# Streaming f32 weights into a hybrid encoder layer: two 1 MB tiles fetched by one 2 MB transfer

## The chip, the cores and the metric

The kernel runs on the 8 cores of one Trainium2 chip, two cores for each 64-token chunk of the sequence. No core talks to another. The metric is the device time of the slowest core in microseconds (us). Every core reads its own full copy of the weights it needs from memory, 304 tiles of 128 rows by 2048 float32 values (1 MB each), and computes in float32.

## The reference

One layer (DEPTH = 1) on x of 256 tokens by 2048 features:

```python
h = _rms(x, norm1_g[l])
proj = h @ w_in[l]          # q, k, v of mixer A; q, k, v of mixer B; bg, cg, xc of mixer C
out_a = _chunked_relpos_attention(qa, ka, va, a_rel_bias[l])
ob = _differential_attention(qb1, qb2, kb1, kb2, vb, lam)
out_b = (_rms(ob, b_subln_g[l]) * (1.0 - lambda_init)).reshape(B, S, B_V_WIDTH)
out_c = _short_gated_conv(bg, cg, xc, c_conv_w[l])
gates = jax.nn.sigmoid(h @ w_gate[l] + b_gate[l])
x = x + (g_a * out_a + g_b * out_b + g_c * out_c) @ w_o[l]
h2 = _rms(x, norm2_g[l])
x = x + jnp.square(jax.nn.relu(h2 @ w_mlp1[l])) @ w_mlp2[l]
```

Almost all bytes are the matrices w_in, w_gate, w_o, w_mlp1 and w_mlp2. A core needs its 64 own rows of x against most of them, and 256 rows of keys against the key columns.

## The kernel before

**The list of loads.** `weight_loads` returns LOADS, 304 entries (kind, i, k), numbered n = 0 to 303, and the host lays the tiles out in memory in just this order. Four pairs of matrices come first (i = 0 to 3), each as 8 groups of three tiles: `("own", i, 2j)`, `("keys", i, j)`, `("own", i, 2j+1)`. So the keys tiles are n = 1, 4, 7, ... within a pair, and a pair has 24 tiles. Behind pair 1 stand 16 tiles of the solo matrix c_g; behind pair 3 all other solo matrices, x_c first (n = 112 to 127), then g_c, v_b, b_g, v_a0, o0, v_a1, o1 and the MLP (up and down, n = 208 to 303).

**The ring.** The tiles go into `raw`, a ring of RING = 8 slots of 1 MB. SyncE (its queue is SPq in the rows) issues one DMA for each tile, with `raw_full[n % 8]` as its semaphore. Ahead of load n it waits until tile n-8 has been used: `wait_for_slot` waits on `own_done` (TensorE has finished with an own or solo tile) or on `split_lo` (VectorE has made the low part of a keys tile). SyncE issues in order, so a load that waits holds back all behind it. The last tile (n = 303) is cut into two halves with semaphores of their own.

**TensorE.** `own_step` multiplies a tile by the 64 own rows (8 matmuls, line L366), `window_step` does the 256-row product of a keys tile in three passes (12 matmuls, L391 to L393) from w_hi and w_lo, which ScalarE (L703) and VectorE (L961) make from the raw tile. In a pair the order in each group is own 2j, own 2j+1, window 2j, window 2j+1. In c_g and x_c each two tiles also get two `halo_step`s (L380), and the slots of both tiles are given up only behind these. In g_c to o0 small products for the attentions (`mix_h`, L478 to L480) run beside the steps. From o1 on there is little beside the own steps. `arrived` names the semaphore and the count that TensorE or ScalarE waits for.

**Other transfers** are x, constants, a copy of the core's own rows of x (behind load 14), and the position biases (`load_rel`, behind load 38, rows of 1 KB), all on SyncE.

Of the kernel before, what the change touches and what calls it, by code (L numbers as in the profile page):

```python
# [25 lines left out]
CHUNK, HD, P = 64, 128, 128  # L26
# [44 lines left out]
def build_trunk(nc, t):  # L71
# [5 lines left out]
    D = t["xw"].shape[1]  # L77
    HALF = D // 2
# [7 lines left out]
    SCALE = HD ** -0.5  # L86
    LAMBDA_INIT = 0.8 - 0.6 * math.exp(-0.3 * 0)
    RING = 8
    SPLIT = 2
    weights = t["weights"]  # L90

# [17 lines left out]
    with ctx:  # L109
# [3 lines left out]
        def sem(name):  # L113
            return ctx.enter_context(nc.semaphore(name))

        raw = sb("raw", [P, RING, D])

# [79 lines left out]
            acc_of[f"down{f}"] = acc_of["o1"]  # L197


        raw_full = [sem(f"raw_full{i}") for i in range(RING)]  # L200
        last_full = sem("last_full")
        x_in = [sem(f"x_in{i}") for i in range(4)]
        first_in, consts_in = sem("first_in"), sem("consts_in")
        gateb_in, x_own_in, rel_in = sem("gateb_in"), sem("x_own_in"), sem("rel_in")
# [65 lines left out]

        def arrived(kind, i, k):
            n = LOADS.index((kind, i, k))
            return raw_full[n % RING], 16 * (n // RING + 1)

        def consumed(kind, i, k):
            return own_done, CONSUMED.index((kind, i, k)) + 1
# [24 lines left out]
        @block.sync  # L301
        def _(sp):
            def wait_for_slot(n):

                kind, i, k = LOADS[n - RING]
                if kind == "keys":
                    sp.wait_ge(*split_done(i, 2 * k + 1))
                else:
                    sp.wait_ge(*consumed(kind, i, k))

            def row_pair(ap, i):
                return ap[i * ROW_STEP:i * ROW_STEP + 2, :]

            def load_gate_biases():
                for g in range(3):
                    sp.dma_start(row_pair(bias_rows, g),
                                 t["b_gate"][0, g * D:(g + 1) * D].rearrange("(h n) -> h n", h=2)) \
                        .then_inc(gateb_in, 16)

            def copy_own_x():  # L320
                for i in range(4):
                    sp.wait_ge(x_in[i], 16)
                for h in range(2):
                    sp.dma_start(x_own[h * CHUNK:(h + 1) * CHUNK, :], x[CHUNK:P, NB - 1, h * HALF:(h + 1) * HALF]) \
                        .then_inc(x_own_in, 16)

            def load_rel():

                for h in range(2):
                    sp.dma_start(rel[h * CHUNK:(h + 1) * CHUNK, :, :],  # L330
                                 bass.AP(t["rel_ext"].tensor, h * MH * EXT + CHUNK + 1,
                                         [[1, CHUNK], [EXT, MH], [1, WINDOW]])).then_inc(rel_in, 16)

            xw = t["xw"].rearrange("(b p) d -> p b d", p=P)
            sp.dma_start(first[:, :], t["first"]).then_inc(first_in, 16)
            for i in range(4):
                cols = slice(i * N, (i + 1) * N)
                sp.dma_start(x[:, :, cols], xw[:, :, cols]).then_inc(x_in[i], 16)
            for n, at in enumerate(LOADS):
                if n >= RING:  # L340
                    wait_for_slot(n)
                rows, slot, full = weights[n * P:(n + 1) * P, :], raw[:, n % RING, :], raw_full[n % RING]
                if n < len(LOADS) - 1:
                    sp.dma_start(slot, rows).then_inc(full, 16)  # L344
                else:

                    sp.dma_start(slot[:, 0:HALF], rows[:, 0:HALF]).then_inc(full, 16)
                    sp.dma_start(slot[:, HALF:D], rows[:, HALF:D]).then_inc(last_full, 16)
                if at == ("own", 0, 3):
                    sp.dma_start(consts[:, :], t["consts"]).then_inc(consts_in, 16)  # L350
                elif at == ("own", 0, 9):
                    load_gate_biases()
                    copy_own_x()
                elif at == ("own", 1, 9):
                    load_rel()
            sp.wait_ge(result_done, 1)
            sp.dma_start(t["out"], result).then_inc(stored, 16)
            sp.wait_ge(stored, 16)

        @block.tensor  # L360
        def _(pe):
# [256 lines left out]
            def stream(name):  # L618
                for k in range(steps(name, KT)):
                    solo_side(name, k)  # L620
                    if k == 0:
                        wait_for_accumulator(name)

                    if k == 0 and name in ("o0", "o1"):
                        pe.wait_ge(*read_of("mixT", ("o0", "o1").index(name)))
                    elif k % (KT // 2) == 0 and name == "up0":
                        pe.wait_ge(*read_of("h2T", k // (KT // 2)))
                    elif k % (KT // 2) == 0 and name.startswith("down"):
                        pe.wait_ge(*read_of("hidT", 2 * int(name[-1]) + k // (KT // 2)))
                    if name in HALF_LOADS:  # L630
                        if k % 2 == 0:
                            pe.wait_ge(*arrived("solo", name, k // 2))
                        elif name == SOLO[-1] and k == KT - 1:
                            pe.wait_ge(last_full, 16)
                        moving = raw[:, slot_of("solo", name, k // 2), (k % 2) * HALF:(k % 2 + 1) * HALF]
                    else:
                        pe.wait_ge(*arrived("solo", name, k))
                        moving = raw[:, slot_of("solo", name, k), :]
                    first, last = k == 0, k == steps(name, KT) - 1
                    if name in VALUES:  # L640
                        done = value_step(name, k, moving, 4)
                    elif name.startswith("down"):
                        f = int(name[-1])
                        done = own_step(acc_of[name], hidT[f % 2][:, TURNED[k], :], moving, f == 0 and first,
                                        f == QUARTERS - 1 and last, cols=1)
                    elif name.startswith("up"):
                        done = own_step(acc_of[name], h2T[:, TURNED[k], :], moving, first, last)
                    elif name in ("o0", "o1"):
                        tile = TURNED[k + KT // 2 if name == "o1" else k]
                        done = own_step(acc_of[name], own_T[:, tile, :], moving, name == "o0" and first,  # L650
                                        name == "o1" and last)
                    else:
                        done = own_step(acc_of[name], own_T[:, k, :], moving, first, last)
                    if name in WITH_HALO:
                        if k % 2 == 1:
                            halo_step(name, k - 1).then_inc(own_done, 1)
                            halo_step(name, k).then_inc(own_done, 1)
                    elif name not in HALF_LOADS or k % 2 == 1:
                        done.then_inc(own_done, 1)
                    if name in ROUNDS:  # L660
                        for j in MIX_H_AT[name].get(k, ()):
                            mix_h(ROUNDS[name], j)
# [661 lines left out]
def weight_tile(load, w_in, w_gate, w_o, w_mlp1, w_mlp2):  # L1324

    kind, i, k = load
    d = w_o.shape[0]
    half, turned = d // 2, turned_tiles(d // P)

    def tile(w, k, col):  # L1330
        return w[k * P:(k + 1) * P, col:col + d]

    def two_tiles(w, row):
        return w[row:row + 2 * P].reshape(2, P, half).swapaxes(0, 1).reshape(P, d)

    if kind == "own":
        return tile(*((w_in, k, 3 * d), (w_gate, k, d), (w_in, k, 0), (w_gate, k, 0))[i])
    if kind == "keys":
        col = (4 * d, 4 * d + half, d, d + half)[i]
        return two_tiles(w_in[:, col:col + half], 2 * k * P)  # L1340
    if i == "g_c":
        return tile(w_gate, k, 2 * d)
    if i in ("v_b", "b_g", "c_g", "x_c"):
        return tile(w_in, k, ("v_b", "b_g", "c_g", "x_c").index(i) * d + 5 * d)
    if i in ("v_a0", "v_a1"):

        w = w_in[:, 2 * d:3 * d].reshape(d, 2, 2, half // 2)[:, :, int(i[-1])]
        return two_tiles(w[2 * k * P:2 * (k + 1) * P].reshape(2 * P, half), 0)
    if i in ("o0", "o1"):
        return tile(w_o, turned[k + len(turned) // 2 if i == "o1" else k], 0)  # L1350
    f = int(i[-1])
    if i.startswith("up"):
        return tile(w_mlp1, turned[k], f * d)
    return two_tiles(w_mlp2, f * d + turned[2 * k] * P)
# [60 lines left out]
```

## Time and profile before

| | us |
|---|---|
| median of 3 runs | 986.34 |
| all runs | 986.05, 986.34, 1077.74 |
| profiled execution, its own time | 987.16 |
| its span (slowest core, core 5) | 985.6 |
| spans of the 8 cores | 976.2 to 985.6 |

Read it so: the time is that of the slowest core; the profiled execution is 1.56 us longer than the span of its slowest core, and 0.82 us over the median. The third run of 1077.74 is the chip's disturbed state and is not compared. All rows below are of core 5. Bytes are in MB of 10^6, so a tile of "1024.0 KB" has 1.0486 MB.

### The profile page before, as it was taken

The page shows a single profiled execution, that of the slowest core. Times are in us where ns is not written, and L with a number is a line of the kernel's source. Part 1 is how long each engine was busy: PE and PEld are TensorE (multiplying, and loading weights), DVE is VectorE, ACT ScalarE, POOL GpSimd, SP SyncE. Part 2 cuts the span into 40 slices and gives each one's busy share as a digit, 9 for nine tenths or more (in the row PEclk, how much of TensorE's full clock was granted, in tenths as well). Part 3 has the DMA queues.
Part 4 walks back from the last instruction along what each step waited for, and adds up shares of the span by engine and source line. Part 5 has one row for each costly group of instructions (what it writes and reads, how often), then busy time and mean ns, then how long its engine had stood idle before and what let it go on. Part 6 is the DMA issues. An engine that isn't in the chain of part 4 may idle for free.

```text
span 985.6 us, 11089 instructions; the slowest of 8 cores (976.2 to 985.6 us)
## 1 busy us (share of the span) xinstructions
PE 838.0 (85%) x4300; PEld 410.5 (42%) x4300; DVE 156.4 (16%) x208; ACT 199.0 (20%) x444; POOL 33.3 (3%) x20
## 2 busy tenths in 40 slices
PE   3999998999999999999999999987666667665666
PEld 1656565434556565234555458462112122121121
DVE  2242321203332213112111112011000000000000
ACT  2241732422425523512121011000000000000000
POOL 0000100200000100100040000000000000000000
PEclk9999999999999999999999999999999999999999
DMA  8999999999999999889999999999999999999996
GB/s 270 335 318 339 339 290 346 342 342 326 339 341 340 335 332 330 280 277 322 343 342 337 334 343 332 338 342 336 341 339 341 341 330 346 340 339 337 345 338 214
DMA packets 46719, 323.96 MB, mean 329 GB/s; under 512 B 5062, under 2 KB 6214, under 8 KB 7884
## 3 DMA queue, kind: packets, MB, share of 16 engines
q1 hardware_dynamic: 46668, 323.25, 97.8%
q8 instruction: 36, 0.59, 0.2%
q14 instruction: 15, 0.12, 0.0%
HBM read 322.44 MB, written 0.26 MB: 327 GB/s over the span
## 4 chain that ended last, share of the span: by engine, by line
PE 48%; DMA 48%; SPq 2%; ACT 1%; issue 1%; DVE 0%; ACTq 0%; DVEq 0%
DMA raw<-weights_dram 48%; PE acc_own L366 16%; PE acc_win L366 6%; PE acc_win L494 4%; PE acc_win L391 4%; PE acc_win L392 3%; PE acc_win L393 3%; PE acc_win L380 3%; PE side L478 2%; PE side L479 2%; PE side L480 2%; PE side L404 1%; SPq L344 1%; PE side L452 1%; PE side L505 1%
## 5 line engine op out<-in xcount | busy, mean ns | idle before, releaser
L366 PE MATMUL acc_own<-raw,own_h 128*64 128x512 f32 x896 | 212.8, 610 | 14.8 <-DMA raw<-weights_dram 11.8
L366 PE MATMUL acc_win<-raw,kT 128*64 128x512 f32 x512 | 125.9, 609 | 65.7 <-DMA raw<-weights_dram 65.2
L366 PEld LDWEIGHTS acc_own<-raw,own_h 128*64 128x64 f32 x896 | 60.7, 138 | 131.8 <-issue 130.1
L961 DVE TENSOR_TENSOR w_lo<-raw,w_hi 128x1024 fp32r<-128x1024 f32 x64 | 77.9, 1225 | 220.4 <-ACT w_hi L703 207.5
L703 ACT ACTIVATE w_hi<-raw 128x1024 fp32r<-128x1024 f32 x64 | 67.0, 1055 | 191.3 <-DMA raw<-weights_dram 113.3
L391 PE MATMUL acc_win<-w_hi,hT_hi 128*128 128x512 f32 x256 | 103.5, 404 | 0.0
L392 PE MATMUL acc_win<-w_hi,hT_lo 128*128 128x512 f32 x256 | 100.0, 390 | 0.0
L393 PE MATMUL acc_win<-w_lo,hT_hi 128*128 128x512 f32 x256 | 99.9, 390 | 0.0
L366 PEld LDWEIGHTS acc_win<-raw,kT 128*64 128x64 f32 x512 | 36.5, 137 | 149.5 <-issue 149.5
L366 PE MATMUL acc_own<-raw,kT 128*64 128x512 f32 x256 | 62.0, 601 | 37.7 <-DMA raw<-weights_dram 37.7
L366 PE MATMUL acc_win<-raw,own_h 128*64 128x512 f32 x256 | 60.2, 610 | 6.7 <-DMA raw<-weights_dram 4.6
L391 PEld LDWEIGHTS acc_win<-w_hi,hT_hi 128*128 128x128 f32 x256 | 48.1, 188 | 35.9 <-issue 26.8
L393 PEld LDWEIGHTS acc_win<-w_lo,hT_hi 128*128 128x128 f32 x256 | 48.0, 188 | 10.4
L392 PEld LDWEIGHTS acc_win<-w_hi,hT_lo 128*128 128x128 f32 x256 | 48.2, 188 | 9.0
L366 PEld LDWEIGHTS acc_own<-raw,kT 128*64 128x64 f32 x256 | 18.3, 136 | 80.1 <-issue 80.1
L1261 DVE TENSOR_TENSOR kT<-acc_win,kT 128x512 f32<-128x512 f32 x1 | 0.7, 692 | 286.6 <-PE acc_win L366 286.6
L478 PE MATMUL side<-w_hi,hT_hi 128*128 128x512 f32 x96 | 40.0, 417 | 0.0
L479 PE MATMUL side<-w_hi,hT_lo 128*128 128x512 f32 x96 | 37.7, 392 | 0.0
L480 PE MATMUL side<-w_lo,hT_hi 128*128 128x512 f32 x96 | 37.4, 389 | 0.0
L366 PEld LDWEIGHTS acc_win<-raw,own_h 128*64 128x64 f32 x256 | 18.0, 139 | 42.3 <-issue 42.3
L380 PE MATMUL acc_win<-raw,own_h 128*32 128x512 f32 x256 | 30.8, 598 | 0.0
L478 PEld LDWEIGHTS side<-w_hi,hT_hi 128*128 128x128 f32 x96 | 18.0, 187 | 19.9 <-issue 16.7
(135 smaller groups left out, 497.3 us busy)
## 6 DMA issues: line engine op xcount, KB each, us to landing
raw<-weights_dram SPq DMA_DIRECT2D x303, 1024.0 KB, 21.1
x<-xw_dram SPq DMA_DIRECT2D x4, 512.0 KB, 9.1
wide<-rel_ext_dram SPq DMA_DIRECT2D x2, 512.0 KB, 21.1
raw<-weights_dram SPq DMA_DIRECT2D x2, 512.0 KB, 19.9
x_own<-x SPq DMA_DIRECT2D x2, 256.0 KB, 19.7
consts<-consts_dram SPq DMA_DIRECT2D x1, 384.0 KB, 22.8
out_dram<-kT SPq DMA_DIRECT2D x1, 256.0 KB, 2.6
first<-first_dram SPq DMA_DIRECT2D x1, 109.0 KB, 2.2
```

The source lines that it names most:

```text
L344: sp.dma_start(slot, rows).then_inc(full, 16)
L366: done = nc.tensor.matmul(acc[h * CHUNK:(h + 1) * CHUNK, c * N:(c + 1) * N], stationary, moving[:, (h * cols + c) * N:(h * cols + c + 1) * N],
L380: done = nc.tensor.matmul(acc_halo[name][j * HALO:(j + 1) * HALO, :], own_h[:, k, 0:HALO], moving[:, j * N:(j + 1) * N], start=(k == 0), s ...
L391: nc.tensor.matmul(o, hT_hi[:, k, tokens], w_hi[:, r, cols], start=(k == 0), stop=False)
L392: nc.tensor.matmul(o, hT_lo[:, k, tokens], w_hi[:, r, cols], start=False, stop=False)
L393: done = nc.tensor.matmul(o, hT_hi[:, k, tokens], w_lo[:, r, cols], start=False, stop=(k == KT - 1))
L478: nc.tensor.matmul(o, h_hi[:, b, tile], pT_hi[:, heads, b, :], start=(b == 0), stop=False)
L479: nc.tensor.matmul(o, h_lo[:, b, tile], pT_hi[:, heads, b, :], start=False, stop=False)
L480: done = nc.tensor.matmul(o, h_hi[:, b, tile], pT_lo[:, heads, b, :], start=False, stop=(b == NB - 1))
L494: done = nc.tensor.matmul(acc[h * CHUNK:(h + 1) * CHUNK, m * width:(m + 1) * width], mixed(k)[:, (2 * m + h) * CHUNK:(2 * m + h + 1) * CHU ...
L703: nc.scalar.activation(w_hi[:, n % SPLIT, :], raw[:, slot_of("keys", i, k // 2), (k % 2) * HALF:(k % 2 + 1) * HALF], ACT.Copy).then_inc(sp ...
L961: nc.vector.tensor_tensor(w_lo[:, n % SPLIT, :], raw[:, slot_of("keys", i, k // 2), (k % 2) * HALF:(k % 2 + 1) * HALF], w_hi[:, n % SPLIT, ...
```

## The change

The host lays two following tiles side by side in memory: row p of pair m holds row p of tile 2m and row p of tile 2m+1, 4096 float32 values or 16 KB. SyncE issues one DMA for both, into the two neighbouring slots, behind both slots' waits. There are four full semaphores in place of eight, and whoever waits for either tile waits for the whole pair. The last pair is loaded as one tile and two halves. The transfers that stood between two loads of one pair (the copy of own rows behind load 14, the position biases behind load 38) now stand behind the pair.

```diff
@@ raw_full
-        raw_full = [sem(f"raw_full{i}") for i in range(RING)]
-        last_full = sem("last_full")
+        raw_full = [sem(f"raw_full{i}") for i in range(FULLS)]      # FULLS = RING // 2
+        half_full = [sem(f"half_full{i}") for i in range(2)]
@@ arrived
-            return raw_full[n % RING], 16 * (n // RING + 1)
+            if n == len(LOADS) - 1:
+                return half_full[0], 16
+            return raw_full[n // 2 % FULLS], 16 * (n // RING + 1)
@@ SyncE
-                if n >= RING:
-                    wait_for_slot(n)
-                rows, slot, full = weights[n * P:(n + 1) * P, :], raw[:, n % RING, :], raw_full[n % RING]
-                if n < len(LOADS) - 1:
-                    sp.dma_start(slot, rows).then_inc(full, 16)
...
+                if n % 2 == 0:
+                    if n >= RING:
+                        wait_for_slot(n)
+                        wait_for_slot(n + 1)
+                    rows, slot, full = slice(n // 2 * P, (n // 2 + 1) * P), n % RING, raw_full[n // 2 % FULLS]
+                    if n < len(LOADS) - 2:
+                        sp.dma_start(raw[:, slot:slot + 2, :],
+                                     weights[rows, :].rearrange("p (a n) -> p a n", a=2)).then_inc(full, 16)
+                    else:
+
+                        sp.dma_start(raw[:, slot, :], weights[rows, 0:D]).then_inc(full, 16)
...
```

SyncE's queue from load 6 to load 15. Before; own_done and split_lo are the two kinds of release, 128x2048 is one tile:

```order
L344 DMA raw<-weights_dram 128x2048 x2
L344 DMA raw<-weights_dram 128x2048 [waits own_done]
L344 DMA raw<-weights_dram 128x2048 [waits split_lo]
L344 DMA raw<-weights_dram 128x2048 [waits own_done] x2
L344 DMA raw<-weights_dram 128x2048 [waits split_lo]
L344 DMA raw<-weights_dram 128x2048 [waits own_done] x2
L316 DMA wide<-b_gate_dram 2x1024 x3
L324 DMA x_own<-x 64x1024 [waits x_in0,x_in1,x_in2,x_in3]
L324 DMA x_own<-x 64x1024
L344 DMA raw<-weights_dram 128x2048 [waits split_lo]
```

The same stretch with the change:

```order
L349 DMA raw<-weights_dram 128x4096
L349 DMA raw<-weights_dram 128x4096 [waits own_done,split_lo]
L349 DMA raw<-weights_dram 128x4096 [waits own_done]
L349 DMA raw<-weights_dram 128x4096 [waits split_lo,own_done]
L349 DMA raw<-weights_dram 128x4096 [waits own_done,split_lo]
L319 DMA wide<-b_gate_dram 2x1024 x3
L327 DMA x_own<-x 64x1024 [waits x_in0,x_in1,x_in2,x_in3]
```

Each load now waits for two releases, in two of three cases one by TensorE and one by VectorE; load 15 has moved ahead of the gate biases and the copy of x.

TensorE at the beginning of pair 3, the steps on tiles 88 (own 3,0) and 90 (own 3,1). Before:

```order
L366 MATMUL acc_own<-raw,own_h 64x512 [waits own_read,raw_full0]
L366 MATMUL acc_own<-raw,own_h 64x512 x3
L366 MATMUL acc_own<-raw,own_h 64x512 [waits raw_full2]
L366 MATMUL acc_own<-raw,own_h 64x512 x3
L391 MATMUL acc_win<-w_hi,hT_hi 128x512 [waits win_read_act,win_read_dve,split_lo]
```

With the change:

```order
L374 MATMUL acc_own<-raw,own_h 64x512 [waits own_read,raw_full0]
L374 MATMUL acc_own<-raw,own_h 64x512 x3
L374 MATMUL acc_own<-raw,own_h 64x512 [waits raw_full1]
L374 MATMUL acc_own<-raw,own_h 64x512 x3
L399 MATMUL acc_win<-w_hi,hT_hi 128x512 [waits win_read_act,win_read_dve,split_lo]
```

TensorE's own work and order are the same; only what the second step waits for has changed, from tile 90 to tiles 90 and 91 together.

## Rows read from the trace of the kernel before

**Rows 1.** The page, parts 1 and 2: busy time, and the span in 40 slices.

```profile
PE 838.0 (85%) x4300; PEld 410.5 (42%) x4300; DVE 156.4 (16%) x208; ACT 199.0 (20%) x444; POOL 33.3 (3%) x20
...
DMA  8999999999999999889999999999999999999996
GB/s 270 335 318 339 339 290 346 342 342 326 339 341 340 335 332 330 280 277 322 343 342 337 334 343 332 338 342 336 341 339 341 341 330 346 340 339 337 345 338 214
DMA packets 46719, 323.96 MB, mean 329 GB/s; under 512 B 5062, under 2 KB 6214, under 8 KB 7884
```

**Rows 2.** Stretches: time, engines busy (instructions), clock, share of the DMA engines, GB/s.

```profile
10.00:20.00 10.00, 5.48 (x16) 1.88 (x14) 2.56 (x8) 3.56 (x6) 0.00 (x0) 1.00 1.03 364
...
300.00:390.00 90.00, 89.21 (x395) 53.88 (x394) 24.70 (x22) 36.84 (x92) 4.54 (x2) 1.00 1.00 334
390.00:450.00 60.00, 58.11 (x334) 18.25 (x332) 15.09 (x17) 25.09 (x71) 2.90 (x1) 0.97 0.89 287
450.00:500.00 50.00, 50.00 (x222) 25.93 (x222) 6.62 (x10) 7.21 (x16) 0.00 (x0) 1.00 1.00 334
...
700.00:800.00 100.00, 64.47 (x274) 19.75 (x272) 0.00 (x0) 4.62 (x6) 0.00 (x0) 1.00 1.00 340
```

**Rows 3.** The same of cores 1 and 2, lowest and highest of the eight.

```profile
700.00:800.00 100.00, 64.96 (x276) 19.83 (x272) 0.00 (x0) 4.62 (x6) 0.00 (x0) 1.00 1.00 336
700.00:800.00 100.00, 64.39 (x272) 19.74 (x272) 0.00 (x0) 4.62 (x6) 0.00 (x0) 1.00 1.00 341
```

**Rows 4.** Waits, and SyncE's own: total us, times, longest.

```profile
PE acc_win L366 <- DMA raw<-weights_dram: 69.8, 64, 2.0
PE acc_own L366 <- DMA raw<-weights_dram: 49.5, 41, 3.1
SPq L309 <- PE acc_own L366: 376.5, 104, 8.2
```

**Rows 5.** Chain of waits in order of time: start, us, what.

```profile
265.69 18.45 DMA raw<-weights_dram
...
286.29 22.44 DMA raw<-weights_dram
311.19 3.65 PE acc_own L366 x16
...
406.54 4.77 ACT keys L775 x16
...
524.93 19.57 DMA raw<-weights_dram
...
956.65 21.38 DMA raw<-weights_dram
978.16 3.67 PE acc_win L366 x16
```

**Rows 6.** TensorE at 156 and 704 us (idle, releaser); L366's waits, 670 to 975 us.

```profile
156.58 3.46 PE L366 MATMUL acc_own<-raw,own_h 128*64 128x512 f32 x8 [3.07 <-DMA raw<-weights_dram]
...
704.29 1.94 PE L366 MATMUL acc_win<-raw,kT 128*64 128x512 f32 x8 [1.09 <-DMA raw<-weights_dram]
...
  DMA raw<-weights_dram: 106.4, 93
```

**Rows 7.** Loads 90 and 91: issued at 293.9 and 294.5 us; landing after issue.

```profile
L344 SPq DMA_DIRECT2D raw<-weights_dram x1: 328/328/328, 293.9 to 293.9; - x1
DMA to landing us min/median/max: 18.3/18.3/18.3
...
L344 SPq DMA_DIRECT2D raw<-weights_dram x1: 331/331/331, 294.5 to 294.5; - x1
DMA to landing us min/median/max: 21.1/21.1/21.1
```

**Rows 8.** Loads issued at 402, 501 to 504, and 700 to 950 us, likewise.

```profile
L344 SPq DMA_DIRECT2D raw<-weights_dram x2: 328/328/328, 402.3 to 403.1; - x2
DMA to landing us min/median/max: 8.1/9.5/10.9
...
L344 SPq DMA_DIRECT2D raw<-weights_dram x2: 327/328/328, 501.1 to 503.6; - x2
DMA to landing us min/median/max: 7.9/8.2/8.4
...
L344 SPq DMA_DIRECT2D raw<-weights_dram x80: 327/328/328, 700.4 to 947.3; - x80
DMA to landing us min/median/max: 20.8/22.8/24.1
```

More of the change, by code:

```diff
@@ L88, in build_trunk @@
     RING = 8
+    FULLS = RING // 2
     SPLIT = 2
@@ L339, in _ @@
             for n, at in enumerate(LOADS):
-                if n >= RING:
-                    wait_for_slot(n)
-                rows, slot, full = weights[n * P:(n + 1) * P, :], raw[:, n % RING, :], raw_full[n % RING]
-                if n < len(LOADS) - 1:
-                    sp.dma_start(slot, rows).then_inc(full, 16)
-                else:
-                    sp.dma_start(slot[:, 0:HALF], rows[:, 0:HALF]).then_inc(full, 16)
-                    sp.dma_start(slot[:, HALF:D], rows[:, HALF:D]).then_inc(last_full, 16)
+                if n % 2 == 0:
[8 more added lines that the diff above has]
+                        sp.dma_start(raw[:, slot, :], weights[rows, 0:D]).then_inc(full, 16)
+                        for h in range(2):
+                            sp.dma_start(raw[:, slot + 1, h * HALF:(h + 1) * HALF],
+                                         weights[rows, D + h * HALF:D + (h + 1) * HALF]).then_inc(half_full[h], 16)
                 if at == ("own", 0, 3):
@@ L633, in stream @@
                         elif name == SOLO[-1] and k == KT - 1:
-                            pe.wait_ge(last_full, 16)
+                            pe.wait_ge(half_full[1], 16)
                         moving = raw[:, slot_of("solo", name, k // 2), (k % 2) * HALF:(k % 2 + 1) * HALF]
@@ L1385 @@
         w2_part = w2[:, :, part].reshape(d_ff, 2 * n)
-        weights.append(np.empty((len(order) * P, d), np.float32))
+        weights.append(np.empty((len(order) // 2 * P, 2 * d), np.float32))
         for j, load in enumerate(order):
-            weights[part][j * P:(j + 1) * P] = weight_tile(load, w_in, w_gate, w_o, w_mlp1, w2_part)
+            weights[part][j // 2 * P:(j // 2 + 1) * P, j % 2 * d:(j % 2 + 1) * d] = weight_tile(load, w_in, w_gate, w_o, w_mlp1, w2_part)
     norm_gains = np.concatenate([norm1_g, norm2_g]).reshape(2 * d // P, P).T
```

## The prediction

> **What bounds the kernel now.** I read the page first, then stretches of it, then who waits for whom, then the chain. The page's DMA row is 9 in 36 of its 40 slices, while TensorE is busy 85% [rows 1]: the weight stream is the first suspect. Where nothing else disturbs it, it moves 340 GB/s with its engines' share at 1.00 [rows 2]; a tile of 1.0486 MB then takes 3.08 us. All 323.96 MB [rows 1] at that rate are 953 us, which leaves 33 us of the span of 985.6 us for start, end and stretches in which the stream is slower. The plainest of these is 390 to 450 us: share 0.89, 287 GB/s [rows 2], so 60 x (340 - 287) / 340 = 9.4 us lost. There the ring is full and SyncE has no slot to load into, because TensorE is slow.
>
> The chain says who leads when. Up to 311 us it changes between loads (the last two from 265.69 and 286.29 us) and steps of TensorE, from 311 to 525 us through TensorE's steps (and a stay of 4.77 us with ScalarE at 406 us), and from 524.93 us to 978 us through loads again, each link a load of some 20 us and one own step, to the last steps at 978.16 us [rows 5]. TensorE's waits for weights, 69.8 and 49.5 us [rows 4], lie nearly all behind 670 us (106.4 us in 93 waits up to 975 us [rows 6]), about one per tile: at 704.29 us it waited 1.09 us, and used the tile in 1.94 us [rows 6]. So there are three parts: the stream and TensorE about level, TensorE leads (311 to 525 us), the stream leads. An added delay counts if it moves TensorE's start of the middle part, the stream's restart at its end, or the stream's rate in the outer parts.
>
> SyncE waits for slots nearly all the time (376.5 us for own steps alone [rows 4]). That is a full queue: in the last part a load lands 22.8 us after its issue [rows 8], or 7.4 tiles. The latency of one transfer is hidden behind seven others.
>
> **Part 1, fewer and larger transfers.** 303 whole-tile issues become 151 of two tiles; the data packets of 8 KB become half as many of 16 KB, if one row makes one packet. SyncE's issue time (0.33 us each [rows 7]) was waiting time anyway: zero. Completion and start-up of a transfer are covered by the queue, 22.8 us deep [rows 8]: zero in the outer parts. What remains is the rate. With the engines' share at 1.00 [rows 2], each 8 KB takes 16 x 8192 / 340 = 385 ns of an engine, and the trace does not split that into a fixed part and bytes. Nearest rows: in the same 100 us the eight cores, which move the same packets, run at 336 to 341 GB/s [rows 3]; and there is a stretch of 364 GB/s at the start [rows 2]. The stream can thus go faster with 8 KB packets, so something other than the packets holds it at 340, and a saving per packet would show only in part. I bound the rate by the cores' scatter, up 1% (some 650 us are led by the stream, 453 behind 525 us and 200 of the first 311, which gives 6.5 us, and 9 us if nearly all were) and down 0.5% (plus 5 us), since nothing in dropping packets adds work for an engine, and take minus 2 us.
>
> The Trainium skill bears on this twice. "DMA: Bandwidth & Descriptors", section Bandwidth, has a fit of 2.0 us per transfer plus its bytes at 436 GB/s, and asks for at least 1 MiB in one; by that fit two tiles cost 8.8 us apart and 6.8 together, which over 151 pairs would be 300 us saved if transfers went one by one. The trace disagrees about the premise: a tile takes 3.08 us here, less than the fit's 4.4, since the next ones are already queued. "HBM Reference", section Specifications, gives 716 GB/s to the two cores of a pair, 358 each; our 340 is 95% of that, and by this rule the packets' size should hardly matter.
>
> **Part 2, the pair lands as one, at the start of TensorE's part.** An even-numbered tile is now there only when the odd one behind it is. This counts where TensorE is near the stream's front just before it takes the lead. At the start of pair 3 the two own steps on tiles 88 and 90 begin at 311.19 us and take 3.65 us, so tile 90 is done at 314.84 us [rows 5]. Tile 90 landed at 293.9 + 18.3 = 312.2 us, tile 91 at 294.5 + 21.1 = 315.6 us [rows 7]. With the change the step on tile 90 starts at 315.6 and ends 1.94 us later [rows 6], 317.6 us: TensorE is 2.8 us late, and behind this point it has work without a pause. Lateness from earlier places adds nothing: at 156.58 us TensorE waited 3.07 us for tile 41 [rows 6], the odd one of its pair, so it lands as before and swallows up to 3 us. After that the same 2 to 3 us come up at other even tiles of pair 2, but they do not add to the bound at tile 90, which is the later of the two. Bounds: 0 (the queue happens to stand 3 us further forward) and 3.3 us, the interval between two tiles. I take 2.8.
>
> **Part 3, a slot freed alone is no longer used alone, where the stream runs dry.** In 390 to 450 us the stream restarts when slots are freed. The halo steps free two slots 0.8 us apart (loads issued at 402.3 and 403.1 us [rows 8]), and they are an even-odd pair, so the pair's load starts 0.8 us later than its first tile did. It is not paid for every pair, since TensorE leads there and the slots are full of tiles that wait for it; what counts is the stream's position when it goes over to full load near 448 us: 0.8 us. At 501.1 and 503.6 us [rows 8] the queue is shallow again, 7.9 us to landing against 8.1 for a load into an almost empty queue, and the slots come 2.5 us apart. A gap there costs up to 2.5 us; since the tile before was still under way I take 0.1, so 0.9 us for this part, bounds 0 and 3.3.
>
> **Part 4, the loads in the outer parts.** In the last part TensorE uses a pair in two steps, 3.9 us [rows 6], after it has landed; of the ring's 8 x 3.08 = 24.6 us, 20.7 are left between issue and landing, where there were 22.8 [rows 8]. Nothing starves at that depth: zero. In pairs 0 to 3 the first slot of a pair can lie idle until the next group frees the second, and a group is three tiles, 9.2 us; loads landed there 18.3 to 21.1 us after issue [rows 7], so 9 to 12 us are left, three tiles and more: zero again. At the very end the last tile is still loaded in halves, so the 3.67 us from 978.16 us [rows 5] stay: zero. The first step of all begins one tile later (3 us), which the wait at 156 us swallows.
>
> **Sum.** 987.16 (profiled) - 2 + 2.8 + 0.9 + 0 = 988.9 us; the median stood 0.8 us under the profiled time, so 988.1, and I say 988 us. A measurement here can tell about 2% from nothing, that is under 966.6 or over 1006.1 us.
>
> **Rivals.**
> (a) *Packets do cost the engines time.* Then halving them raises the rate. For it speaks that 364 GB/s are possible [rows 2] and that the share is 1.00, for an engine limit; against it, that all cores stop at 336 to 341. With 1 to 1.5% more, 986.3 + 3.7 - 9.5 to 14 = 976 to 981 us; to pass the 2% it needs 2.5% more rate, 349 GB/s: 966 us.
> (b) *The ring of four starves the stream.* Four slots of 2 MB are only as good as seven tiles, less what TensorE holds. Place: 300 to 525 us and the pair groups, where the first slot of every third pair waits a whole group. It decides from the point at which TensorE holds a landed pair longer than 24.6 - 6.2 - 3 = 15.4 us (3 us to start a transfer into an empty queue: the 8 us of rows 8 less one tile and what is under way). If each of the some 15 pairs in 300 to 390 and 450 to 500 us opens a gap of 1.5 us more, 22 us are added: 1010 us, slower. Against it: in these stretches TensorE leads, so most gaps cost nothing, and the share was 1.00 in 300 to 390 and 450 to 500 us [rows 2].
> (c) *Longer rows suit the memory worse.* Each engine now reads twice as long from one place; if two cores of a pair get in each other's way more, 1 to 1.5% of rate is lost: 996 to 1006 us. No row speaks for it.
> (d) *The rows are still cut at 8 KB*, so that nothing changes but the waits: 986.3 + 3.7 = 990 us, inside the forecast's range.
>
> **Chances.** The forecast with (d), 983 to 996 us: 0.68. (a) within 2%, 967 to 983: 0.14; (a) beyond: 0.04. (c) and a mild (b), 996 to 1006: 0.09; (b) in full: 0.05. The range 977 to 1000 takes in the bounds of parts 1 to 3 (987 - 9 to 987 + 5 + 6.6) and leaves out about 0.15. Faster by over 2%: 0.04; within: 0.91; slower: 0.05.
>
> **What the profile after would show.** Packets of the stream: some 19,000 fewer if the rows go as 16 KB. Rate at 700 to 800 us: 340 to 342 GB/s; at 345 or more (a) holds, at 336 or less (c). Landing of a pair 20 to 21 us after issue in that part. The own steps on tiles 88 and 90 parted by a wait of about 3 us, or both later. The share in 390 to 450 us about 0.87, and 1.00 from 450 us; if it falls under 0.97 in 300 to 390 or 450 to 530 us, (b) holds. The forecast would be wrong if the rate moves by over 1%.

## The result, and the profile after

| | before | after |
|---|---|---|
| median, 19 runs each | 987.66 us | 991.51 us |
| profiled execution, its own time | 987.16 us | 990.43 us |
| its span (slowest core) | 985.6 us (core 5) | 988.9 us (core 7) |
| spans of the 8 cores | 976.2 to 985.6 us | 978.2 to 988.9 us |
| median span of the 8 cores | 981.7 us | 983.7 us |

Some executions of every kernel are several per cent longer, with some cores at a lower clock; the ratio here and the ratios and medians of experiments 1 to 4 and 12 leave them out, and experiments 5 to 8, where nearly all were so, go by cores 0 and 1. The changed kernel takes 1.0043 times as long, with a 95% interval of 1.0030 to 1.0056. That is 4 us more, well inside the 2%, and inside the range forecast.

All rows after are of core 7. Line numbers have moved: own steps are L374, SyncE's pair loads L349. The page, parts 1 and 2:

```profile
PE 850.3 (86%) x4300; PEld 423.0 (43%) x4300; DVE 156.8 (16%) x208; ACT 199.4 (20%) x444; POOL 33.3 (3%) x20
...
PEclk9999999999999999999999999998989998899899
DMA  9999999999999999889999999999999999999996
...
DMA packets 24974, 323.94 MB, mean 328 GB/s; under 512 B 2646, under 2 KB 3798, under 8 KB 5468
```

There are 21,745 packets fewer than in [rows 1]; 2,416 of these are small ones of under 512 B, so some 19,300 of the weights' own packets went: a row of 16 KB does go as one packet. TensorE is busy 12 us more with the same 4300 matmuls, and its clock row has eights in the last third, where that of the kernel before is all nines:

```profile
PEclk9999999999999999999999999999999999999999
```

The stretches, to hold against [rows 2] (time, busy (instructions) of PE, PEld, DVE, ACT, POOL, then clock, DMA share, GB/s):

```profile
300.00:390.00 90.00, 90.00 (x398) 53.45 (x395) 24.15 (x23) 37.02 (x92) 4.54 (x2) 1.00 0.98 328
340.00:350.00 10.00, 10.00 (x50) 6.42 (x48) 2.45 (x2) 5.38 (x12) 0.00 (x0) 1.00 0.90 324
390.00:450.00 60.00, 58.11 (x340) 21.04 (x338) 14.38 (x16) 21.47 (x61) 2.90 (x1) 1.00 0.87 308
450.00:500.00 50.00, 50.00 (x219) 24.24 (x216) 7.40 (x10) 10.15 (x24) 0.00 (x0) 1.00 1.00 335
500.00:510.00 10.00, 9.66 (x73) 6.44 (x73) 1.94 (x2) 4.27 (x7) 1.36 (x1) 1.00 0.94 303
700.00:800.00 100.00, 70.76 (x275) 24.22 (x274) 1.30 (x3) 4.02 (x5) 0.65 (x1) 0.90 1.00 340
```

The same last stretch of cores 0 and 6:

```profile
700.00:800.00 100.00, 70.45 (x276) 23.90 (x274) 0.00 (x0) 4.62 (x6) 0.00 (x0) 0.90 1.00 344
...
700.00:800.00 100.00, 68.85 (x272) 23.68 (x272) 0.00 (x0) 4.61 (x6) 0.00 (x0) 0.91 1.00 341
```

The eight cores run at 340 to 344 GB/s there, five of them at 344, against 336 to 341 in [rows 2, 3]. Where TensorE leads, the stream has small gaps that it had not: 0.90 in 340 to 350 and 0.94 in 500 to 510 us, where core 5 before had 0.99 and 1.00.

The waits, and SyncE's own (total us, times, longest), to hold against [rows 4]:

```profile
PE acc_win L374 <- DMA raw<-weights_dram: 61.6, 31, 3.1
PE acc_own L374 <- DMA raw<-weights_dram: 48.6, 24, 7.3
...
SPq L312 <- PE acc_own L374: 415.1, 103, 13.7
```

Half as many waits for weights, each nearly twice as long. The 7.3 us is the wait ahead of the first step of all. It shows in TensorE's timeline (start, us, instruction, [idle before it <- what ended it]); first before, core 5:

```profile
15.97 3.68 PE L366 MATMUL acc_own<-raw,own_h 128*64 128x512 f32 x8 [1.22 <-DMA raw<-weights_dram]
```

and after, core 7:

```profile
19.67 3.35 PE L374 MATMUL acc_own<-raw,own_h 128*64 128x512 f32 x8 [7.30 <-DMA raw<-weights_dram]
```

Tile 0 can be used from 19.8 us on, when tile 1 has landed too, and no longer from 16.0 us on (medians of the eight cores). The chain in order of time, to hold against [rows 5]:

```profile
316.54 3.58 PE acc_own L374 x16
...
411.82 4.77 ACT keys L783 x16
...
525.15 19.60 DMA raw<-weights_dram
...
959.69 18.37 DMA raw<-weights_dram
978.19 7.10 PE acc_win L374 x32
```

The steps on tiles 88 and 90 are 5.35 us later on this core than at 311.19 us on core 5 before, and no wait parts them. ScalarE's keys come 5.3 us later. Yet the chain goes over to loads at 525.15 us, 0.2 us later than before. The last load in the chain lands at 978.1 us, as before, but it is another one: before it was tile 302, and the steps on 302 and 303 follow (x16, 3.67 us); after it is the pair 300 and 301, and four steps follow (x32, 7.10 us). The very last landing, that of tile 303, moved from 980.5 to 983.0 us between these two cores. Two cores aren't a comparison, so I took points of every core's trace (releases of slots by TensorE, landings of loads) and the medians over the eight cores, in us:

| | to the own step on tile 152 (v_b) | from there to landing of tile 163 | tiles 163 to 303 landing | last landing to end |
|---|---|---|---|---|
| before | 517.3 | 23.6 | 435.8 | 5.0 |
| after | 518.5 | 26.1 | 431.4 | 6.0 |

The last 140 tiles come 4.4 us faster, and everything else is slower. Medians of columns don't add up to the time. The means of the eight cores do: +2.6, +2.6, -4.3 and +1.3 us are the 2.2 us by which the mean span grew (981.2 to 983.4), and for the slowest cores (5 before, 7 after) +3.7, +2.8, -4.0 and +0.8 us are the 3.3 us between their spans. The experiments ask what causes each column. TensorE's last part, waits of L374 from 670 to 975 us (total, times), and the loads issued from 700 to 950 us, to hold against [rows 6, 8]:

```profile
  DMA raw<-weights_dram: 87.2, 46
```

```profile
L349 SPq DMA_DIRECT2D raw<-weights_dram x41: 327/328/328, 700.3 to 946.3; - x41
...
DMA to landing us min/median/max: 18.1/20.5/21.4
```

### The profile page after: what moved, and what is told of

Read it like the earlier page. It is cut to its first block, busy times and chain, and to the rows that moved or that the text cites. A ratio compares the mean times of both kernels' runs of the same rounds, so it can differ in the third digit from the quotient of the medians.

```text
span 988.9 us, 10938 instructions; the slowest of 8 cores (978.2 to 988.9 us)
## 1 busy us (share of the span) xinstructions
PE 850.3 (86%) x4300; PEld 423.0 (43%) x4300; DVE 156.8 (16%) x208; ACT 199.4 (20%) x444; POOL 33.3 (3%) x20
## 4 chain that ended last, share of the span: by engine, by line
PE 62%; DMA 35%; ACT 1%; issue 1%; SPq 0%; DVE 0%; ACTq 0%; DVEq 0%
DMA raw<-weights_dram 35%; PE acc_own L374 20%; PE acc_win L374 9%; PE acc_win L399 6%; PE acc_win L400 5%; PE acc_win L401 5%; PE acc_win L502 3%; PE acc_win L388 3%; PE side L486 3%; PE side L487 2%; PE side L488 2%; PE side L412 2%; PE acc_own L502 1%; PE side L460 1%; PE side L513 1%
## 5 line engine op out<-in xcount | busy, mean ns | idle before, releaser
L374 PE MATMUL acc_own<-raw,own_h 128*64 128x512 f32 x896 | 212.1, 610 | 22.7 <-DMA raw<-weights_dram 21.2
L374 PE MATMUL acc_win<-raw,kT 128*64 128x512 f32 x512 | 133.7, 667 | 56.8 <-DMA raw<-weights_dram 56.3
L374 PEld LDWEIGHTS acc_own<-raw,own_h 128*64 128x64 f32 x896 | 60.5, 139 | 140.2 <-issue 139.0
L374 PEld LDWEIGHTS acc_win<-raw,kT 128*64 128x64 f32 x512 | 44.2, 152 | 140.8 <-issue 140.8
L374 PE MATMUL acc_own<-raw,kT 128*64 128x512 f32 x256 | 67.0, 669 | 27.4 <-DMA raw<-weights_dram 27.4
L374 PE MATMUL acc_win<-raw,own_h 128*64 128x512 f32 x256 | 61.2, 623 | 7.3 <-DMA raw<-weights_dram 5.3
L374 PEld LDWEIGHTS acc_own<-raw,kT 128*64 128x64 f32 x256 | 22.4, 151 | 70.6 <-issue 70.6
L374 PEld LDWEIGHTS acc_win<-raw,own_h 128*64 128x64 f32 x256 | 18.5, 143 | 43.3 <-issue 43.3
```

Source lines behind the costliest of these rows:

```text
L374: done = nc.tensor.matmul(acc[h * CHUNK:(h + 1) * CHUNK, c * N:(c + 1) * N], stationary, moving[:, (h * cols + c) * N:(h * cols + c + 1) * N],
```

## Experiments 1 to 4: the change taken apart, on one chip

The change does four things at once: one issue behind two slots' waits, one count for two tiles, one transfer, rows of 16 KB. Each kernel does some of them.

**e2, joint issue only.** Two transfers of 8 KB rows, each with its own semaphore, but both issued behind both waits:

```diff
-                if n >= RING:
+                pair = paired(n, LAST)
+                if n >= RING and not (pair and n % 2):
                     wait_for_slot(n)
+                    if pair:
+                        wait_for_slot(n + 1)
```

> Old memory layout, one 1 MB transfer and one semaphore for each tile as before; only SyncE waits for both slots of a pair ahead of its two transfers. If the coarse release starves the stream between tiles 113 and 163 (theory A), this alone makes tile 163 land 4 to 7 us later than before and the kernel 4 to 7 us slower. If the loss is from the joint landing (theory C), no difference to before within 1 us.

**e3, joint landing only.** Each tile is issued behind its own slot's wait; both add to the even tile's semaphore, and whoever uses either waits for 32:

```diff
+            if paired(n, LAST):
+                if n % 2 == 0:
+                    counted[own_slot] += 32
+                own_slot -= n % 2
```

> Old layout, 1 MB transfers issued as before, each as soon as its own slot is free; only the semaphore is shared by a pair, so TensorE and ScalarE wait for both tiles. Theory A: the stream is hardly touched, 0 to 3 us over before (TensorE up to 3 us later where it leads, and some 1 us at the end, where it has two more tiles left when the last pair lands). Theory C: 4 to 7 us over before.

**e1, one transfer of 2 MB with 8 KB rows.** Issue and landing joint, the layout in memory as before:

```diff
+                        both = weights[n * P:(n + 2) * P, :].rearrange("(a p) n -> p a n", a=2)
+                        sp.dma_start(raw[:, n % RING:n % RING + 2, :], both).then_inc(full, 16)
```

> As the changed kernel (one 2 MB transfer for each pair, both slots waited for, one semaphore), but the two tiles lie in memory as before, so a row is 8 KB and there are as many packets as before. Theory A (longer rows raise the rate of the stream, the coarse ring costs some 8 us): rate as before, 338 to 340 GB/s in 700 to 900 us; no gain, all of the cost: 6 to 9 us over the kernel before. Theory B (the rate rose because there are half as many transfers and completions): 342 to 344 GB/s, and the time of the changed kernel, 3 to 5 us over before.

**e4, the pairs of 16 KB rows only outside TensorE's part** (tiles 0 to 111 and 160 to 295), single tiles else:

```diff
+    return m < last - 1 and (m < 112 or 160 <= m < 296)
```

> Pairs with 16 KB rows as in the changed kernel for tiles 0 to 111 and 160 to 295, single tiles with 8 KB rows for 112 to 159 (where the stream runs dry) and for the last 8. Theory A: the rate's gain is kept (3 us up to tile 163 is partly lost in TensorE's part, 3.7 us behind it) and the coarse ring's cost is gone: 2 to 5 us faster than before, 6 to 9 us faster than the changed kernel. If the stretch from 112 to 159 is not the place of the loss: as the changed kernel, 3 to 5 us over before.

Measured, with the median of the runs (how many in brackets), the ratio to the kernel before with its interval, and the stretches of the profiled execution as above (us):

| | median (runs) | ratio | to tile 152 | to tile 163 | to 303 | to end |
|---|---|---|---|---|---|---|
| before | 981.8 (16) | 1 | | | | |
| e2 joint issue | 983.2 (6) | 0.9994 (0.996 to 1.0028) | 514.7 | 25.3 | 432.0 | 5.1 |
| e3 joint landing | 988.9 (5) | 1.0068 (1.0016 to 1.0121) | 518.0 | 23.2 | 434.8 | 5.7 |
| e1 both, one transfer | 985.8 (5) | 1.0026 (0.9986 to 1.0065) | 517.2 | 24.8 | 432.2 | 6.4 |
| e4 outer pairs, 16 KB | 984.3 (1) | none | 519.0 | 23.4 | 429.9 | 5.9 |

**The joint landing is what costs.** Joint issue alone (e2) can't be told from the kernel before, though 4 to 7 us more were expected of it if it starved the stream. Joint landing alone (e3), of which that same view expected 0 to 3 us, costs 0.7%, 7 us in the median. With issue and landing joint (e1) it is 4 us, with an interval that takes in 1 and overlaps e3's, so the landing's share is known in its sign and not in its size. e4 was expected 2 to 5 us under the kernel before and its one run is 2.5 us over it; it still lands jointly at the start. There is no profile of the kernel before from this chip, so the stretches are compared with e2's.

Read by columns. *To tile 152:* the three kernels in which tiles land jointly are 2.5 to 4.3 us later than e2. The first steps show where it starts; e2, then e1, core 0 of each (own steps are L377 and L392 there):

```profile
15.90 3.46 PE L377 MATMUL acc_own<-raw,own_h 128*64 128x512 f32 x8 [1.96 <-DMA raw<-weights_dram]
```

```profile
18.92 3.68 PE L392 MATMUL acc_own<-raw,own_h 128*64 128x512 f32 x8 [5.67 <-DMA raw<-weights_dram]
```

From e2 to e1 the median release of tile 0 is 3.6 us later, that of tile 26 3.9, tile 41 2.8, tile 90 3.4, tile 152 2.5. The lateness of the first step is carried through pairs 0 to 3, because TensorE hardly waits for weights there. In e3 tile 90 is released 4.8 us later than in e2, yet 4.9 to 8.2 us after tile 91 has landed (the eight cores): with a step of 1.94 us, nothing waited for tile 91 there. In the kernel before it waited from 27 to 317 us for only 2.4 us (median; 1.0 to 5.2 us), and core 5, on which my prediction stood, has the most. Core 0 of before, L366's waits in that stretch:

```profile
PE acc_own L366 <- DMA raw<-weights_dram: 2.3, 3, 1.7
```

*To tile 163:* e2, e1 and after, where the issue is joint, take 24.8 to 26.1 us; e3, e4 and before, where tiles are issued alone there, 23.2 to 23.6. The joint issue costs some 2 us where the ring runs dry. *To 303:* e1 has one transfer in place of two and is no faster than e2 (432.2 and 432.0); e4 with 16 KB rows takes 429.9, 2.1 us less than e2. The number of transfers gives nothing. e3's median is not read here: its cores 0 and 1 took 444 to 445 us, because TensorE was granted a clock of 0.81 there and the stream had to wait for it (share 0.89); its other six have a median of 432.3. Core 0 of e3:

```profile
540.00:680.00 140.00, 138.97 (x886) 88.00 (x884) 18.36 (x31) 11.61 (x17) 1.02 (x1) 0.81 0.89 304
```

*To end:* the joint landings e3 and e1 have 0.6 and 1.3 us more than e2. e4 has 0.8 us more with single tiles at the end; six of its eight cores had a clock of 0.81 there, and its other two end their last step as e2 does. Core 6 of e4:

```profile
965.00:975.00 10.00, 7.07 (x26) 2.03 (x24) 0.69 (x1) 0.00 (x0) 0.00 (x0) 0.81 0.39 141
```

The clock goes with the landing too. Stretches 700 to 800 us, core 0 of e2 and of e1:

```profile
700.00:800.00 100.00, 64.84 (x274) 20.06 (x276) 0.00 (x0) 4.62 (x6) 0.00 (x0) 1.00 1.00 343
```

```profile
700.00:800.00 100.00, 68.10 (x276) 23.37 (x272) 0.00 (x0) 4.62 (x6) 0.00 (x0) 0.93 1.00 342
```

Both did the same work from the same stream. In e2 TensorE waits once for each tile, in e1 once for two; the mean clock of e2's cores is 0.992 to 0.996, of e1's 0.943 to 0.971. Core 0 of e3 has 0.93 in this stretch too, but six of e3's cores also have a part of it at 0.81, so e3's mean of 0.939 to 0.951 is not the landing's alone. The DMA share stays 1.00, so in this stretch the clock costs nothing. At the very end it does: on cores 1 and 3 of the changed kernel the clock falls to 1.2 GHz for part of the last four steps, which take 8.80 us in place of 7.10, and from the last landing to the end are 7.6 and 8.1 us, against 4.4 to 6.3 on the other six. Core 3 after:

```profile
968.43 8.80 PE acc_win L374 x32
```

Neither core is the slowest of that execution.

## Experiments 5 to 8: pairs only where the stream leads

On a second chip, with both kernels again as they are.

> The kernel before, unchanged, for a profile on the same chip as the next three. No difference to itself. Each kernel's landings and own steps in the next runs are read against this one.

> The changed kernel, unchanged, on the same chip as its counterpart. Theory A from the runs so far: TensorE enters its part some 3 us later (joint landing), tile 163 lands 2 to 4 us later still against TensorE's position (joint issue), the stream gains 3 to 4 us over the 140 tiles behind it (16 KB rows), and the last landing is followed by 1 to 2 us more of own steps: 3 to 5 us over before in all. If the rate gain was a difference of chips, tiles 163 to 303 take as long as in the kernel before, and the sum is 6 to 9 us over it.

**e7**, pairs of 16 KB rows only for tiles 160 to 295; start, pairs of matrices, middle and tail as before:

```diff
+    return m < last - 1 and (160 <= m < 296)
```

> Single tiles and 8 KB rows for tiles 0 to 159 and 296 to 303, pairs with 16 KB rows for 160 to 295 only, where the stream leads and the queue is deep. Theory A: nothing of the cost, all of the late gain: 2 to 4 us faster than before, 6 to 8 us faster than the changed kernel. If 16 KB rows bring nothing: as before within 1 us.

**e8**, pairs for all tiles but the last eight:

```diff
+    return m < last - 1 and (m < 296)
```

> The changed kernel, but its last 8 tiles are single 1 MB transfers as in the kernel before. If two tiles landing as one leave TensorE a backlog at the end, this takes back 1 to 2 us of the changed kernel's time, by a shorter way from the last landing to the end; if the end is bound by the last half tile alone, nothing.

The medians over all runs (before 1009.1, e6 1014.5, e7 1009.7, e8 1012.8 us) carry little here; only e8 has a ratio, 1.0033 (0.9958 to 1.0107), which tells nothing from 1. Cores 0 and 1, from the span table of the profiled executions, e5 (before), e6 (after), e7, e8 in this order:

```profile
core 0: 974.0 us, clock 0.991
core 1: 980.4 us, clock 0.989
```

```profile
core 0: 986.0 us, clock 0.960
core 1: 982.9 us, clock 0.967
```

```profile
core 0: 976.7 us, clock 0.965
core 1: 975.7 us, clock 0.964
```

```profile
core 0: 982.8 us, clock 0.962
core 1: 978.6 us, clock 0.968
```

Over all runs the median of these two cores' mean span is 978.9 us before (17 runs), 984.5 in e6, 980.0 in e7, 983.2 in e8. With the pairs taken out of the first 160 tiles and of the tail, 4.5 of the 5.6 us are gone; with the tail's pairs alone taken out, 1.3. But e7 was expected 2 to 4 us under the kernel before, and on these two cores it is 1 us over it. The stretches agree: the step on tile 152 of cores 0 and 1 comes at 511.5 and 517.3 us before, 521.8 and 520.9 in e6, 516.7 and 515.8 in e7. Tiles 163 to 303 (median of eight) take 434.8 us before, 429.8 in e6, 431.7 in e7 and 430.5 in e8: the gain of 16 KB rows again, 3 to 5 us. The tail, end of the chain of core 0, e6 and then e8:

```profile
973.59 8.69 PE acc_win L374 x32
982.37 0.69 DVE kT L1269
```

```profile
975.05 3.67 PE acc_win L392 x16
978.81 0.69 DVE kT L1287
```

Single, tile 300 is used as it lands; joint, it waits for tile 301, which lands 5.0 us before the last half, and TensorE then has four steps of 1.8 us to do (2.2 us on core 0 of e6, where the clock falls to 1.2 GHz for part of them). With the joint tail the step on tile 302 ends 0.6 us behind the last landing, with the single one 0.4 us ahead of it (medians of after and e6; of before, e5 and e8), and the last step 1 us later likewise.

## Experiments 9 to 11: the stream alone

These kernels leave the whole layer out and only load: all 304 tiles into the same ring, each slot loaded again as soon as its load before has landed. One row of TILES tiles is 8, 16 or 32 KB:

```diff
-    KT, RING, TILES = D // P, 8, 1
+    KT, RING, TILES = D // P, 8, 2
-                sp.dma_start(raw[:, slot, :], rows).then_inc(full, 16)
+                sp.dma_start(raw[:, slot:slot + 2, :], rows.rearrange("(p a) n -> p a n", a=2)).then_inc(full, 16)
```

> The weight stream by itself: all 304 tiles as in the kernel before (1 MB transfers, 8 KB rows, 8 in flight, each issued when the transfer 8 before it has landed), x and the constants ahead of it, and nothing computed; it leaves out the whole layer, and what it stores is a part of the last tiles. No engine but SyncE takes part, so this measures the rate alone. 319 MB at the rates seen beside the computation (338 to 342 GB/s) are 932 to 943 us.

> The same stream with 2 MB transfers of 16 KB rows, 4 in flight; again nothing is computed. Theory A (longer rows are worth 0.7 to 1.1% of rate): 7 to 10 us shorter than with 8 KB rows. If the late gain of the changed kernel came from how TensorE's waits and the stream fit together: the same within 2 us.

> The same stream with 4 MB transfers of 32 KB rows, 2 in flight, nothing computed. If the gain goes by a fixed cost for each row, halving the rows once more gives half of the step from 8 to 16 KB, 3 to 5 us; if two transfers in flight are too few, it is slower than with 16 KB.

Median (and range) of four runs each: 973.77 us (971.04 to 978.02), 966.73 us (964.09 to 969.52), 964.86 us (963.29 to 965.70). The DMA parts of the pages, slowest core, 8, 16 and 32 KB (packets; then the load queue's packets, MB, and its share of the engines' time):

```profile
DMA packets 44503, 321.70 MB, mean 330 GB/s; under 512 B 4937, under 2 KB 5073, under 8 KB 5330
...
q1 hardware_dynamic: 44498, 321.66, 98.0%
```

```profile
DMA packets 22612, 321.67 MB, mean 333 GB/s; under 512 B 2505, under 2 KB 2641, under 8 KB 2898
...
q1 hardware_dynamic: 22610, 321.65, 98.8%
```

```profile
DMA packets 11667, 321.66 MB, mean 334 GB/s; under 512 B 1289, under 2 KB 1425, under 8 KB 1682
...
q1 hardware_dynamic: 11666, 321.65, 99.1%
```

From 8 to 16 KB the stream gains 7.0 us, 0.7%, and the ranges are apart. The three kernels also differ in the size and number of their transfers (1, 2 and 4 MB, with 8, 4 and 2 under way); that this by itself gives nothing is known only from e1 and e2. From 16 to 32 KB the median falls by 1.9 us, but the ranges overlap and the median span of the eight cores rises from 959.5 to 960.8 us, so no gain is shown.

Span times (1 - share) is the time in which the queue's engines moved no packet: median of the eight cores 14.4, 8.6 and 8.7 us. Span times share, the packets' own time, is 953.3, 951.3 and 952.4 us. So of the step from 8 to 16 KB some 6 us are time without a packet and some 2 us the packets' own. But most of the 6 us lie at the end of the stream: by the same reckoning 2.2 us are between 100 and 900 us, and 3.5 us behind 900 us. The end of core 3, 8 KB and then 16 KB:

```profile
950.00:960.00 10.00, 0.00 (x0) 1.00 0.81 301
960.00:974.30 14.30, 0.00 (x0) 1.00 0.17 68
```

```profile
950.00:960.00 10.00, 0.00 (x0) 1.00 0.48 185
960.00:965.53 5.53, 0.00 (x0) 1.00 0.17 68
```

Why the engines run dry for longer there is not shown. Between 100 and 900 us the median rate is 337.0 GB/s with 8 KB and 339.0 with 16 KB, 0.6% more; on the 436 us of tiles 163 to 303 that would be 2.5 us.

## Experiment 12: the pairs in the last part only, again

The kernel of e7, on another chip.

> The kernel with pairs and 16 KB rows for tiles 160 to 295 alone, once more, since its first measurement was on a chip where most cores were disturbed. Theory A: no cost before tile 160, the gain of the rate behind it, worth 0.7% of the 140 tiles' 435 us: about 3 us faster than before (ratio 0.997). What speaks against: on the two quiet cores of the first measurement its median was 1 us over the kernel before; if that is the truth, something behind tile 160 takes the gain back, and the ratio is 1.000 to 1.002.

Its runs take 0.9958 of the kernel before (0.9923 to 0.9993): median 990.7 us of five against 995.8 us of eleven. The end of its slowest core's chain is that of before:

```profile
965.55 15.77 DMA raw<-weights_dram
981.46 3.67 PE acc_win L392 x16
```

This is the only version measured as faster than the kernel before, if by little: it pays for no joint wait at the start and at the end (5.2 us from the last landing). That it keeps the gain in rate is not shown: tiles 163 to 303 take 433.8 us in its profiled execution, inside what kernels with 8 KB rows took on other chips (432.0 to 435.8 us), and there is no profile of the kernel before from this chip. On the chip of e7 cores 0 and 1 showed no gain over before (980.0 and 978.9 us), so 0.4% is what one chip showed and not a rule.

## Why the prediction was right, and where it wasn't

The forecast of 988 us, no change that 2% can tell, held: 991.5 us, in the forecast's own range of 983 to 996. The sum of its terms was +1.7 us on the profiled time, the two profiled executions are 3.3 us apart and the medians 3.9. But the terms were off in ways that cancel.

- **Part 1, the rate: mis-sized.** I took -2 us. Over the last 140 tiles the runs show -3 to -5 us on one chip (e6, e7, e8 against e5), -4.4 between before and after, and -2 on another chip (e4 against e2); the whole stream alone shows -7.0 us, of which half are at its end. It is the 16 KB row that does it, since e1 has the large transfer without it and gains nothing over e2. My argument that the spread of the cores at 336 to 341 GB/s limits a saving for the packets was the weak point: that spread is among cores with the same packets and says nothing of what fewer packets bring. In a stretch of 100 us the gain, 1% of 340 GB/s, is no larger than the spread, so my marks (340 to 342, or 345) could not tell the two; the sum over 140 tiles could. Rival (a) had the direction, but less than its 1 to 1.5% was left of the whole time, and its mechanism is not shown: in the stream alone 8 KB take an engine 387.1 ns in a short packet and 386.1 ns in a long one.
- **Part 2, the joint landing: near in size on one chip, wrong in place.** I predicted 2.8 us, by tile 90 waiting for tile 91. On one chip tile 90 is 3.4 us later in e1 than in e2, but 3.6 us of lateness stand there from tile 0 on, and in e3 the lateness at tile 90 is there without any wait for tile 91.
- **Part 4, the start: the step that failed.** "The first step of all begins one tile later (3 us), which the wait at 156 us swallows" put it at zero. It measured 3.6 us at tile 0 and 3.4 us at tile 90 on one chip. The wait of 3.07 us in [rows 6] is of core 5 alone; the median core waited 2.4 us in the whole 290 us, and TensorE then has new waits of its own (after: 2.2 to 11.2 us; the two cores with 10.0 and 11.2 are the two slowest of that execution, so the waits for pairs within pairs 0 to 3, which I put at nothing, may well set the time). The mistake was to read "the stream and TensorE about level" off one core's chain where TensorE leads from its first step on. Between the executions before and after only 0.4 us is left in the median at tile 90 (314.1 and 314.4 us), while cores 0 and 1 of e6 are at tile 152 in the mean 7 us behind e5 and 5 us behind e7; how much of this is chance between executions stays open.
- **Part 4, the tail: missed.** I put it at zero because the last tile is still loaded in halves. But ahead of it tile 300 waits for 301, and the four steps left then take longer than the last loads: +1.0 us in the median, 0.8 between the slowest cores, 1.7 more where the clock falls in these steps, and gone but for 0.1 to 0.3 us where the last eight tiles are single (e8, e12).
- **Part 3, the ring where it runs dry: mis-sized.** 0.9 us predicted, 2.5 measured between before and after, some 2 by e2 and e1 against e3 and e4 (e12, with single tiles there, took 24.4 us, so executions scatter by about 1 us); inside my bounds of 0 to 3.3. The place seems to be 500 to 510 us, where I took 0.1 us because a tile was still under way and the share fell to 0.94.
- **The rest of part 4**, landing 20.7 us after issue and no starving from 700 us on: 20.5 us and a share of 1.00.
- **Rivals.** (d), rows still cut at 8 KB, is out by the packets. (c) is out: the rate rose. (b) is there in a mild form, 0.90 in 340 to 350 and 0.94 in 500 to 510 us, but the share stays at 0.98 over 300 to 390 us (0.96 to 0.99 on the eight cores) and at 1.00 over 450 to 500 us, and the full 22 us did not come, since TensorE waited 0 to 0.8 us for weights from 317 to 525 us.

The Trainium skill, "DMA: Bandwidth & Descriptors", section "Anatomy of one DMA", counts about 2.0 us for each transfer, fitted on transfers that GpSimd issues. With SyncE issuing into a full queue the runs show nothing of it: e1 issues half as many transfers as e2, and its last part takes 432.2 us against 432.0.

## What to carry to other kernels

With a full queue, larger transfers bring nothing by being fewer; longer rows bring somewhat (8 to 16 KB 0.7% of a pure stream, half of it at its end; 16 to 32 KB nothing that can be told from the scatter). A merged transfer makes a ring coarser at both ends, and it pays for this at three places that are no part of the steady state: the first use, where the ring runs dry, and the last use. So merge only where the stream leads, keep single tiles at the start, the turn and the tail, and read such waits off all the cores, not off the slowest one.

## What the runs showed of the hardware

- **A byte takes about as long in a long packet as in a short one.** In the stream alone a packet of 8 KB takes 387 ns in the mean (307 ns at least), one of 16 KB 772 ns (608 at least). What went was mostly time without a packet, 14.4 to 8.6 us a core, more than half of it behind 900 us. I had looked for a fixed part inside the 385 ns.
- **TensorE's granted clock follows the form of its waits.** In 700 to 800 us of before it waits about 1.1 us ahead of each tile and the clock is 1.00 [rows 2, 6]; after, 1.9 us (87.2 / 46) ahead of each two, and the clock is 0.90 to 0.93, a mixture of 2.4 and 1.2 GHz. The work is the same. TensorE was busy 6 us more in 100 us, all of it in time that it had waited before. This is the same in every profile taken: in 700 to 970 us the median clock is 0.99 to 1.00 where tiles are used one by one (before, e2, e5) and 0.81 to 0.92 where they land in twos (e3 and e4, the lowest, also by the level told next).
- **There is a third level.** Besides 1.00 and 0.50 of the full clock, TensorE was granted 0.81, on cores 0 and 1 of e3 over all of 540 to 680 us. No run shows what brings it about. There TensorE was busy 139 of 140 us on core 0 and led: the stream fell to 304 GB/s, and cores 0 and 1 ended at 996.0 and 989.0 us against 974.7 to 983.5 on the others.
- **The chips differ by more than the change.** The kernel before took 981.8, 995.8 and (two runs) 993.5 us on three of them. Only kernels of one chip can be compared at this size.
